# A folded long convolution interleaved with its projections, and filter work in one more place of each expert pair

## The edit

The Fourier transforms use a symmetry about the middle of the 256 tokens. The values of the first 128 tokens and those of the last 128 in reverse order are added and subtracted; a sum and a difference of 128 rows each give the even and the odd frequencies, in products over one tile of rows instead of two. The inverse makes an even and an odd part of 128 times each, and their sum and difference are the two halves. Foldings, unfoldings and gates are on VectorE and read the second half backwards. The forward constants for the filters are reordered alike (even frequencies first). The projection tiles are computed in another order, the value channels (16 to 23) first, and the transforms lie between them. The constants are loaded third; weights of the projection, of the output projection and of the last experts follow in the order shown.

The filter work of the first experts gets a sixth place in each pair, between the gate and the up products, on every engine, and empty places after its sine layers and after its sums. In the latent attention the modulation takes three places before the score loop instead of eight, and three of four rounds of the loop instead of one of three; there are twelve modulation steps.

```diff
-    f, s = np.arange(L)[None, :], np.arange(L)[:, None]
+    f, s = np.concatenate([np.arange(0, L, 2), np.arange(1, L, 2)])[None, :], np.arange(L)[:, None]
     w = 2 * np.pi * ((f * s) % (2 * L)) / (2 * L)
     alt = np.where(np.arange(L) % 2 == 0, 1.0, -1.0)
     real, imag = np.cos(w), -np.sin(w)
     imag[:, 0] = alt
     ahead = np.concatenate([real, imag], axis=1)
-    back_r = 2 * np.cos(w).T / (2 * L)
-    back_r[0] /= 2
-    back_i = -2 * np.sin(w).T / (2 * L)
-    back_i[0] = alt / (2 * L)
-    back = np.concatenate([back_r, back_i], axis=0)
+    w = 2 * np.pi * ((f * (2 * s[0:P] + 1)) % (4 * L)) / (4 * L)
+    real, imag = np.cos(w), -np.sin(w)
+    imag[:, 0] = -alt[0:P]
+    folded = np.concatenate([real, imag], axis=1)
+    back = 2 * folded.T / (2 * L)
+    back[0] /= 2
+    back[L] /= 2
     tl = np.linspace(0.0, 1.0, L, dtype=np.float32)[:, None]
     deltas = np.abs(np.linspace(np.log(0.3) / 1e-2, np.log(1.5) / 1e-2, D, dtype=np.float32))
     decay = np.exp(-tl * deltas)
     fold = lambda a, n: a.reshape(n, P, -1).transpose(1, 0, 2).reshape(P, -1)
-    fourier = np.concatenate([fold(ahead, 2), fold(back, 4), fold(decay, 2)], axis=1).astype(np.float32)
+    fourier = np.concatenate([fold(ahead, 2), folded, fold(back, 4), fold(decay, 2)], axis=1).astype(np.float32)
...
-        gated_from = lambda o, k: u[:, 16 + k, :] if o == 0 else u[:, k, :]
+        front = lambda k: u[:, k:k + 4, 0:P]
+        rear = lambda k: u[:, k:k + 4, TOKENS - 1:P - 1:-1]
+        quad = lambda ap: ap.rearrange("p (k t) -> p k t", k=4)
+        folded_in = lambda hv: slots[slot_of["fourier",]][:, 1024 + 1024 * hv:2048 + 1024 * hv].rearrange(
+            "p (i k t) -> p i k t", i=TT, k=4)
...
                         if e0 == 0:
-                            s.wait_ge(*at("filled", *{"two0": ("scores2", 15), "two1": ("back_time", 1, 1, 3)}[layer]))
+                            s.wait_ge(*at("filled", *{"two0": ("scores2", 15), "two1": ("back_time", 1, 1, 1)}[layer]))
+                            if layer == "two1":
+                                s.wait_ge(*at("long_gated", 1))
                             s.wait_ge(*at("stored", "mod_two1", 2))
...
-            for c0 in range(0, 3 * D, BANK):
+            def into_long(c0):
                 load(("hy_in", c0), a["hy_in_cols"][c0 // BANK])
-            load(("fourier",), a["k_fourier"][:, 0:2048], keep=True)
+
+            into_long(2 * D)
+            into_long(2 * D + BANK)
+            load(("fourier",), a["k_fourier"][:, 1024:2048], keep=True)
+            into_long(0)
 
             def spectrum_load(o, hv):
                 cols = slice(hv * BANK, (hv + 1) * BANK)
@@ -534,6 +546,8 @@
                 s.wait_ge(*at("kept", kind, 1, 3))
             for hv in range(2):
                 spectrum_load(0, hv)
+            for c0 in range(BANK, 2 * D, BANK):
+                into_long(c0)
...
                             yield
-                        yield
-                        yield
+                        for _ in range(3):
+                            yield
                         t.wait_ge(*at("both_sides", q, o))
...
                         made.then_inc(*done(T, ("filled", kind, layer, pr), *(("spent", layer, kind, e0 + c) for c in range(2))))
+                        if kind == "gate":
+                            step()
                     step()
...
             product_rows("mla_down", h_cols, KD, 448, step)
-            step()
             t.wait_ge(*at("lat_scaled"))
             rows_to_cols("cq_c", lambda i, k: lat[:, i, k * P:(k + 1) * P], 2)
             rows_to_cols("ckv_c", lambda i, k: lat[:, i, Q_LORA:384], 1)
@@ -1135,8 +1151,6 @@
             product_rows("uq", cq_c, 2, 1536, step)
             t.wait_ge(*at("drained", "ckv_c", 0))
             product_rows("ukv", ckv_c, 1, 2048, step)
-            for _ in range(4):
-                step()
             t.wait_ge(*at("q_nope", 1))
             rows_to_cols("qn_c", lambda i, h: q2[:, i, h * 192:h * 192 + NOPE], 8)
             t.wait_ge(*at("k_nope", 1))
...
-                if n % 3 == 2:
+                if n % 4 != 3:
                     step()
...
             normed_cols(4, h_rows)
             for k0 in range(0, KD, 2):
                 t.wait_ge(*at("drained", "cols", 4, k0))
-            n = 0
-            for c0 in range(0, 3 * D, BANK):
-                ws = columns(weights("hy_in", c0), BANK)
-                for f in range(4):
+
+            def project(*ns):
+                for n in ns:
+                    c0, f = n // 4 * BANK, n % 4
+                    ws = columns(weights("hy_in", c0), BANK)
                     b = take("hy_in", n)
                     products(b[:, 0:TOKENS], [(ws[:, k, f * P:(f + 1) * P], h_cols[:, k, :]) for k in range(KD)]
                              ).then_inc(*done(T, ("filled", "hy_in", n), *([("spent", "hy_in", c0)] if f == 3 else [])))
-                    n += 1
-            fc = weights("fourier")
-            ahead = fc[:, 0:1024].rearrange("p (k f) -> p k f", k=TT)
-            back = fc[:, 1024:2048].rearrange("p (k t) -> p k t", k=4)
+
+            def turn_folded(o, hv):
+                t.wait_ge(*at("folded", o, hv))
+                for i in range(TT):
+                    b = take("z_rows", o, hv, i)
+                    for k in range(4):
+                        made = transpose(b[:, k * P:(k + 1) * P], folded_in(hv)[:, i, k, :])
+                    made.then_inc(*done(T, ("filled", "z_rows", o, hv, i)))
+
+            def forward(o, hv):
+                ahead = weights("fourier")[:, 0:512].rearrange("p (k f) -> p k f", k=4)
+                for f4 in range(4):
+                    i = (0, 1, 1, 0)[f4]
+                    b = take("spectrum", o, hv, f4)
+                    t.wait_ge(*at("drained", "z_rows", o, hv, i))
+                    products(b[:, :], [(ahead[:, f4, :], h_rows[:, i, hv * BANK:(hv + 1) * BANK])]
+                             ).then_inc(*done(T, ("filled", "spectrum", o, hv, f4)))
+
+            def inverse(o, hv):
+                back = weights("fourier")[:, 512:1024].rearrange("p (k t) -> p k t", k=4)
+                for odd, f4s in ((1, (1, 2)), (0, (0, 3))):
+                    b = take("back_time", o, hv, odd)
+                    for f4 in f4s:
+                        t.wait_ge(*at("product", o, hv, f4))
+                    for dt in range(4):
+                        made = products(b[:, dt * P:(dt + 1) * P], [(prod[hv][f4][:, dt * P:(dt + 1) * P], back[:, f4, :]) for f4 in f4s])
+                    keys = [("spent", "fourier")] if (o, hv, odd) == (1, 1, 0) else []
+                    made.then_inc(*done(T, ("filled", "back_time", o, hv, odd), *keys))
+
+            project(16, 17, 18, 19, 20, 21)
+            turn_folded(0, 0)
+            project(22)
+            forward(0, 0)
+            project(23, 0, 1)
+            turn_folded(0, 1)
+            project(2)
+            forward(0, 1)
+            project(3)
             shift_row_of("two1")
-            for o in range(2):
-                for hv in range(2):
-                    if o:
-                        t.wait_ge(*at("drained", "back_time", 0, hv, 3))
-                    else:
-                        t.wait_ge(*at("convolved", 19 + 4 * hv))
-                    for i in range(TT):
-                        b = take("z_rows", o, hv, i)
-                        for k in range(4):
-                            made = transpose(b[:, k * P:(k + 1) * P], gated_from(o, hv * 4 + k)[:, i * P:(i + 1) * P])
-                        made.then_inc(*done(T, ("filled", "z_rows", o, hv, i)))
-                for hv in range(2):
-                    for f4 in range(4):
-                        b = take("spectrum", o, hv, f4)
-                        t.wait_ge(*at("drained", "z_rows", o, hv, 1))
-                        products(b[:, :], [(ahead[:, i, f4 * P:(f4 + 1) * P], h_rows[:, i, hv * BANK:(hv + 1) * BANK]) for i in range(TT)]
-                                 ).then_inc(*done(T, ("filled", "spectrum", o, hv, f4)))
-                for hv in range(2):
-                    pairs_ = [take("back_time", o, hv, dt) for dt in (0, 2)]
-                    for dt in (1, 3):
-                        bank_of["back_time", o, hv, dt] = pairs_[dt // 2]
-                    for f4 in range(4):
-                        t.wait_ge(*at("product", o, hv, f4))
-                        for dt in range(4):
-                            made = products(pairs_[dt // 2][:, dt % 2 * TOKENS:(dt % 2 + 1) * TOKENS],
-                                            [(prod[hv][f4][:, dt * P:(dt + 1) * P], back[:, f4, :])],
-                                            start=f4 == 0 and dt % 2 == 0, stop=f4 == 3, loose=True)
-                            if f4 == 3:
-                                keys = [("spent", "fourier")] if (o, hv, dt) == (1, 1, 3) else []
-                                made.then_inc(*done(T, ("filled", "back_time", o, hv, dt), *keys))
+            inverse(0, 0)
```

(214 more changed lines are left out.)

## The program it belongs to

```python
def bidir_long_conv(u, h_fwd, h_bwd, bias):
    B, L, D = u.shape
    k2 = jnp.concatenate([h_fwd, jnp.zeros((1, D), jnp.float32), h_bwd[:0:-1]], axis=0)
    k_f = jnp.fft.rfft(k2, axis=0)
    u_f = jnp.fft.rfft(u.astype(jnp.float32), n=2 * L, axis=1)
    y = jnp.fft.irfft(u_f * k_f[None], n=2 * L, axis=1)[:, :L]
    return (y + u.astype(jnp.float32) * bias.astype(jnp.float32)).astype(u.dtype)
...
def hyena_mixer(h, w_in, b_in, conv_w, conv_b, f_w1, f_b1, f_freq1, f_w2, f_b2, f_freq2,
                f_w3, f_b3, f_freq3, f_w4, filt_bias, w_out):
    B, L, _ = h.shape
    C = 3 * D_MODEL
    u = h @ w_in + b_in
    u = lax.conv_general_dilated(u, conv_w[:, None, :].astype(u.dtype), window_strides=(1,),
                                 padding=((SHORT_CONV // 2, SHORT_CONV // 2),),
                                 dimension_numbers=('NWC', 'WIO', 'NWC'),
                                 feature_group_count=C) + conv_b
    x1, x2, v = jnp.split(u, 3, axis=-1)
    filt = hyena_filters(L, f_w1, f_b1, f_freq1, f_w2, f_b2, f_freq2, f_w3, f_b3, f_freq3, f_w4)
    z = v
    for o, gate in enumerate((x1, x2)):
        z = gate * bidir_long_conv(z, filt[:, o, 0], filt[:, o, 1], filt_bias[o])
    return z @ w_out
...
    c_act = jax.nn.silu(c.astype(jnp.float32))
    for i in range(DEPTH_2):
        mod = (c_act @ ada_w[i].astype(jnp.float32) + ada_b[i].astype(jnp.float32)).astype(x.dtype)
        sh1, sc1, g1, sh2, sc2, g2 = jnp.split(mod, 6, axis=-1)
        h = modulate(rms_norm(x, norm_mix_g[i]), sh1, sc1)
        j = i // N_MIXERS
        if i % N_MIXERS == 0:
            y = mla_mixer(h, cos, sin, mla_w_down[j], mla_q_a_g[j], mla_kv_a_g[j], mla_w_uq[j],
                          mla_w_ukv[j], mla_q_norm_g[j], mla_k_norm_g[j], mla_w_o[j])
        else:
            y = hyena_mixer(h, hy_w_in[j], hy_b_in[j], hy_conv_w[j], hy_conv_b[j],
                            hy_f_w1[j], hy_f_b1[j], hy_f_freq1[j], hy_f_w2[j], hy_f_b2[j], hy_f_freq2[j],
                            hy_f_w3[j], hy_f_b3[j], hy_f_freq3[j], hy_f_w4[j], hy_filt_bias[j], hy_w_out[j])
        x = x + g1[:, None, :] * y
        h = modulate(rms_norm(x, norm_ffn_g[i]), sh2, sc2)
        x = x + g2[:, None, :] * hier_moe_2(h, moe_wg[i], moe_bg[i], moe_we[i], moe_be[i],
                                          moe_w_gate[i], moe_w_up[i], moe_w_down[i])
    return x
...
    x = first_block(
...
    return second_block(
...
```

## Baseline

| | value |
|---|---|
| median of 3 runs | 1482.53 us (1482.21 to 1485.78) |
| profiled execution, its own time | 1490.99 us |
| its span in the trace | 1489.2 us |
| TensorE busy | 1312.6 us (88%) |
| VectorE busy | 557.2 us (37%) |
| ScalarE busy | 278.2 us (19%) |
| GpSimd busy | 144.7 us (10%) |
| mean DMA rate | 317 GB/s, 472.12 MB |
| chain that ended last | TensorE 64%, DMA 19%, VectorE 11% |

### Profiler output for the unedited kernel

How to read it: one execution, slowest core, us unless ns; L and a number is a source line. 1 busy time by engine, 2 the same in 40 slices (tenths; PEclk the granted TensorE clock), 3 DMA queues, 4 the chain that set the end, 5 groups by cost and what they waited for, 6 DMA issues and landing times.

```text
span 1489.2 us, 15147 instructions
## 1 busy us (share of the span) xinstructions
PE 1312.6 (88%) x6180; PEld 665.7 (45%) x6180; DVE 557.2 (37%) x1247; ACT 278.2 (19%) x583; POOL 144.7 (10%) x189
## 2 busy tenths in 40 slices
PE   3999978899799989898899867599998799998897
PEld 1455325655333344333343332346443587655332
DVE  1385434633334143233243133333332443644223
ACT  2203522112101011011011031222111212203110
POOL 0000100002001101101010114100111000001110
PEclk9999989999789999999999988899999899999989
DMA  9935984748989999999999694966698920395993
GB/s 370 409 139 233 376 327 185 282 165 314 388 345 400 426 428 426 426 422 394 406 422 429 274 355 189 389 258 237 279 426 345 390 77 1 118 419 214 418 426 153
DMA packets 48588, 472.12 MB, mean 317 GB/s; under 512 B 11644, under 2 KB 11919, under 8 KB 21272
## 3 DMA queue, kind: packets, MB, share of 16 engines
q1 hardware_dynamic: 33080, 430.79, 70.3%
q0 software_dynamic: 14224, 36.29, 7.0%
q10 hardware_dynamic: 1200, 3.90, 0.7%
HBM read 466.42 MB, written 29.96 MB: 333 GB/s over the span
## 4 chain that ended last, share of the span: by engine, by line
PE 64%; DMA 19%; DVE 11%; ACT 2%; issue 2%; POOL 1%; SPq 0%; DVEq 0%; POOLq 0%; ACTq 0%
PE bank L575 25%; PE bank L806 18%; DMA weights<-in_up_one 9%; PE bank L842 8%; PE bank L976 5%; PE bank L580 4%; DMA work<-h_two,slot_ids 3%; PE bank L681 2%; DMA spare<-in_ada_b 2%; PE bank L985 2%; DMA weights<-in_mod_one_cols 2%; DMA work<-filter_nyquist 1%; DVE x L1553 1%; ACT work L2129 1%; DVE work L1263 1%
## 5 line engine op out<-in xcount | busy, mean ns | idle before, releaser
L806 PE MATMUL bank<-weights,work 128*64 128x512 f32 x1408 | 335.3, 604 | 11.0 <-DMA weights<-in_up_one 10.9
L806 PEld LDWEIGHTS bank<-weights,work 128*64 128x64 f32 x1408 | 113.2, 139 | 211.3 <-issue 193.0
L842 PE MATMUL bank<-weights,work 128*64 128x512 f32 x704 | 166.3, 624 | 12.6 <-ACT work L2231 12.4
L575 PE MATMUL bank<-work 64*128 64x128 f32 (+9 forms) x808 | 113.1, 301 | 10.1 <-DVE work L1878 4.3
L580 PE MATMUL bank<-ident,work 128*128 128x128 f32 x558 | 87.1, 293 | 37.6 <-DVE work L1262 18.0
L842 PEld LDWEIGHTS bank<-weights,work 128*64 128x64 f32 x704 | 54.7, 143 | 108.8 <-issue 108.8
L580 PEld LDWEIGHTS bank<-ident,work 128*128 128x128 f32 x558 | 64.9, 149 | 83.9 <-DVE work L1262 27.9
L1266 DVE SCALAR_TENSOR_TENSOR work<-bank,work,gates_row 128x512 f32<-128x512 f32 x64 | 47.9, 750 | 120.7 <-PE bank L842 120.6
L575 PEld LDWEIGHTS bank<-work 128*64 128x64 f32 (+2 forms) x808 | 68.2, 165 | 53.8 <-issue 26.0
L1585 DVE TENSOR_TENSOR work<-bank,work 128x512 f32<-128x512 f32 x16 | 11.1, 692 | 215.8 <-PE bank L806 215.8
L2220 ACT ACTIVATE work<-bank 128x512 f32<-128x512 f32 (+1 forms) x32 | 15.7, 491 | 401.4 <-PE bank L806 401.4
(11 more groups left out here) (308 smaller groups left out, 1381.8 us busy)
## 6 DMA issues: line engine op xcount, KB each, us to landing
weights<-in_gate_one SPq DMA_DIRECT2D x32, 2048.0 KB, 15.7
weights<-in_up_one SPq DMA_DIRECT2D x32, 2048.0 KB, 18.4
weights<-in_down_one SPq DMA_DIRECT2D x32, 2048.0 KB, 14.9
weights<-in_mod_two_cols SPq DMA_DIRECT2D x24, 2048.0 KB, 12.9
weights<-in_both_two SPq DMA_DIRECT2D x24, 2048.0 KB, 19.0
weights<-in_mod_one_cols SPq DMA_DIRECT2D x12, 2048.0 KB, 18.1
weights<-in_down_two SPq DMA_DIRECT2D x12, 2048.0 KB, 17.8
weights<-in_hy_in_cols SPq DMA_DIRECT2D x6, 2048.0 KB, 21.5
```

What stands on the lines that cost most here:

```text
L575: made = nc.tensor.matmul(out_ap, l, r, start=start and n == 0, stop=stop and n == len(pairs) - 1, skip_group_check=loose)
L806: made = nc.tensor.matmul(b[halves64[c], 0:width], cols[c][:, k, :], ws[:, k, :], start=k == 0, stop=k == KD - 1, skip_group_check=True)
L842: made = nc.tensor.matmul(b[halves64[c], :], m["act_cols"][j][:, ft, halves64[c]], wd[c][:, ft, hs], start=ft == 0, stop=ft == n_ft - 1, s ...
```

## A guess before measuring

The prediction took TensorE to bound the convolution and weight transfers the last experts. It summed 1482.5 - 25 (convolution) - 3 (attention) + 5 (late loads) = 1459.5 us, range 1448 to 1473 us.

## Timing with the edit

New time over old: 0.9629, so faster.

The changed kernel took 1426.02 us (median of 4 runs, 1421.95 to 1432.99), the kernel before 1482.37 us on the same chips: ratio 0.9629, interval 0.9592 to 0.9666. By the ratio it is about 55 us faster; 23 us were forecast, and 1426 us lies far under the range of 1448 to 1473 us.

The account below looks back on a forecast made before the run.

Parts of the forecast that it names:

- First experts, forecast 0: First experts: the sixth place for filter work counts as nothing, since their weights bound them.
- Attention, forecast 3 us: Latent attention: 12 us gained ahead of the score loop, 9 us lost inside it, net 3 us less.
- the term ahead of the score loop: Latent attention: the chain loses a bias load of 9.4 us and 2.6 us of work tied to it, together 12 us.
- Inside the loop the forecast: Latent attention's score loop: five more modulation steps at 1.85 us go in, costing 9 us.
- Convolution, forecast 25 us: Long convolution: halved transforms save 13.9 us forward and 13 us inverse, less 2 us of new waits; net 25 us less.
- 2 us of new waits: Long convolution: allowance against the savings, with projections around VectorE's chains and less VectorE work there than TensorE work.
- the projections lie around the chains of VectorE: Long convolution: projections stay as they are, around VectorE's chains; only 2 us of new waits allowed.
- Late weight loads, forecast to cost 5 us: Before and in the last experts: 12 us of DMA idleness absorb most, but token gathers meet a full queue; 5 us added.
- the term at nothing: First experts: the sixth place for filter work, counted as nothing because their weights bound them.

## Review

### Why the prediction was wrong: two parts counted too small, one cost that did not come

The direction was right, the size was not: 55 us were won and 23 forecast. Cut at the same places of the program, the means of eight traces (the two kernels, each of the three parts alone, and three variants) give 29.2 us in the convolution (without the variant that has its transforms behind the projections), 14.1 in the attention and its experts, 11.1 in the first experts and 0.8 in the last experts, together 55.2 us. That this meets the timed 55 us so closely is partly luck, since single stretches differ by up to 11 us between traces of the same code.

- **First experts, forecast 0, came some 11 us or more: this step failed.** The prediction said that the sixth place for filter work counts for nothing since the weights bound these experts. That is right for most of the stretch (DMA share 0.99 to 1.01), not for its beginning: from 377 to 437 us the kernel before moved 355 GB/s at a share of 0.86, and two other traces with the same places have 0.86 and 0.89. TensorE stood there for the sine of ScalarE (5.2 us) and for the two-sided sums of VectorE (3.1 us), and the mean granted clock was 0.84. The first experts' weights load into slots that TensorE has to free, so what was not moved then came later in full, as the share was near 1 from there on. With the new places both windows up to 500 us run at 427 and 426 GB/s; by this pair of traces that is (427 - 355) GB/s x 60 us + (426 - 410) GB/s x 63 us = 5.3 MB more, or 12 us of transfer, and 8 us by the means of all traces from 347 us on. With the filter part alone the kernel took 1464.62 us, ratio 0.9865, 12 to 28 us less. With the sixth place but without the empty ones it took 1472.31 us, about half of the win.
- **Attention, forecast 3 us, came 14 us by the traces and 11 by one pair of timed kernels: the term ahead of the score loop was mis-sized.** The prediction counted 12 us gained ahead of the loop and 9 us lost inside. Up to the transposes of the queries, the stretch ahead of the loop fell from 84.6 us to 62.2 us with this part alone, 22 us, and all eight traces agree to about 1 us. VectorE's program waited 23.2 us in one piece for a bias row that loads only after the previous sums are stored. The prediction took from the chain only the load of 9.4 us; the store of 5.8 us and GpSimd's 1.5 us between the two stood right ahead of it. TensorE's modulation products ahead of the loop fell as well, from 18.5 to 6.3 us. Inside the loop the forecast held: TensorE's modulation products grew from 7.7 to 17.3 us, and the stretch up to the same output product behind it by 9 us in the mean of the traces (53.0 to 61.9 us). With the part put back in the changed kernel it took 1438.85 us, 11 us (3 to 20) more; with the part alone the kernel took 1478.71 us, 2.2 us less with an interval of 4.4 us either way. So the shorter way to the loop is in every trace, but the size in time stays open between some 2 and 14 us.
- **Convolution, forecast 25 us, came 29 us: right mechanism, slightly low.** The prediction took 13.9 us from the forward transform and 13 us from the inverse, and allowed 2 us of new waits. The forward group fell from 27.8 to 14.4 us, the three groups of the inverse from 29.3 to 17.4 us. No new wait came: TensorE waits 1.3 us in the whole stretch (on the first columns, as before), and 1.3 us of old waits are gone. These terms are 26.6 us; which work the other 2.6 us belong to stays open. With this part alone the kernel took 1453.25 us, ratio 0.9821.
- **Why it worked was put in too weakly.** The prediction said that the projections lie around the chains of VectorE, and took that as a detail that keeps waits small. It is a condition of the win: with all folded transforms behind the projections the same arithmetic needed 171.1 us instead of 142.9, as long as the unfolded ones (172.7), and the kernel took 1468.62 us, ratio 0.9927. TensorE then stands 20.9 us for VectorE, and part of that is a load of a filter spectrum that nothing hides any more, 14.6 us on the chain. Each half of 512 channels has some 12 us of VectorE (four products of 2.1 us, 1.4 us of unfolding, 2.8 us of gating and folding) for some 9 us of TensorE (transposes 1.0, forward 3.6, inverse 4.4), so TensorE is no longer the limit of the transforms by themselves.
- **Late weight loads, forecast to cost 5 us: this step failed too, no cost shows.** The output matrix's second half waits for the Fourier constants' slot, and four loads of 2 MB queue behind it. TensorE waited for none of them; idle DMA time before the last experts took them in (share 0.40 before, 0.71 at the same place now), and gathers took 10.4 and 10.7 us where they took 11.3. The last experts need 146.0 us with the late loads and 146.8 without, a difference far within the 7 us by which single executions differ.

The main cause of the outcome is thus twofold: 29 us from a transform of half the work on TensorE whose VectorE chains lie under projections, and some 25 us by the traces (11 in the first experts, 14 in the attention) from two changes of places that took bare waits away. In timed runs the convolution part alone won 27 us, the filter part alone 20, and the attention part 2 alone and 11 inside the changed kernel. Of the 32 us that the forecast missed, 11 are the term at nothing, 11 the attention, 5 the cost that did not come and 4 the convolution; the last 1 is rounding and the last experts.

### What to carry to other kernels

A stretch that is bound by transfers on average can still lose time at its beginning: look at the DMA share slice by slice, and count every slice under 1.0 that a late engine causes as time that does not come back. When work is moved out of an in-order program, count the whole wait that goes with it (here 23.2 us of one engine), not the last link of the chain. Halving the work of the busiest engine paid here only with the next engine's chains and loads covered by other work; check that by the order of calls, not by busy time.

### What the runs showed of the hardware

In the last experts the granted clock of TensorE fell behind some waits for a gather of token rows. In the kernel before, TensorE stood 1.7 us until a gather of 11.3 us had landed, did its transposes in 1.3 us and stood 1.3 us for ScalarE; the down product behind it (16 records) was then slow. Two windows, the first around a down product without such a wait, the second around the slow one (busy time and records by engine, granted clock, DMA share, GB/s):

```profile
1386.90:1390.60 3.70, 3.67 (x18) 1.61 (x20) 0.75 (x1) 0.00 (x0) 0.00 (x0) 1.00 1.00 411
1414.80:1421.30 6.50, 6.44 (x18) 2.22 (x20) 0.75 (x1) 0.00 (x0) 0.00 (x0) 0.56 1.02 432
```

The busy time is 6.44 us in place of 3.67. The lower of the two levels is 1.2 GHz, half of 2.4, and 0.56 is a window nearly all at it. The Trainium skill, page "TensorE: Matmul & The Clock Gate", section "HAM oscillation — how this bites in real kernels", describes a kernel in which a wait for a transfer between short groups of products sets the array back to half rate, so that the next group starts slow. The slow group here, 6.44 against 3.67 us, looks the same, but behind a shorter wait than the 3 to 5 us of that kernel. It does not happen after each such wait either: in the changed kernel the down product behind one gather (0.9 us of waiting) took 5.35 us and behind the next (1.0 us) 3.65 us, and with the filter part alone it took 3.65 us behind 1.3 us. What decides between the two stays open. The two traces with about 150 us for the last experts, the kernel before and the one with the attention part alone, have two such slow groups each (6.5 us twice, and 6.5 and 6.6 us); the two with 143.5 us and the same code there, with the filter part or the sixth place alone, have none. The groups account for some 6 us of the difference.
